# PEER's v rows gathered sixteen to a token, and their products on 32 columns in four column groups

## The chip, the cores and the metric

The kernel runs on one core of a Trainium2 chip. Its metric is the device time of one execution in microseconds, the median of several runs. Everything is float32 except a causal mask added in bfloat16.

## What is computed

A trunk of two layers over 512 tokens of width 1024. Layer 0 is stick-breaking attention (16 heads of 64), layer 1 a sliding-window attention with sinks; both end with their own PEER channel mixer, which the change is about:

```python
q = (xt @ w_query).reshape(T, PEER_HEADS, 2, PEER_HALF)
sc = jnp.einsum('thpc,hpnc->thpn', q, sub_keys)
...
expert = i1 * PEER_KEYS + i2          # (T, 8 heads, 16)
gate = jax.nn.softmax(cand_s, axis=-1)
...
h = jnp.einsum('cd,chkd->chk', xc, expert_u[ec])
coef = (gc * jax.nn.gelu(h.astype(jnp.float32))).astype(xc.dtype)
return jnp.einsum('chk,chkd->cd', coef, expert_v[ec])
```

Each of the 512 tokens picks 16 experts for each of 8 heads. For each pick, a row of expert_u (1024 numbers, 4 KB) is multiplied with the token to one number, a gelu and a gate turn it into a coefficient, and the row of expert_v with this coefficient is added to the token.

## The kernel before, in words

Tokens are worked on in two halves of 256, two tiles of 128 each. PEER runs in four **stages** (layer 0 first half, second half, layer 1 first half, second half) of 16 **units**, a unit being one head of one tile: 64 units in all, each in a **slot** of its own. In the slots of the first three stages numbered 2, 3, 5, 6, 8, 9, 11 and 12 (PAIR_SLOTS) the attention of the next stage is worked on beside it, one pair of heads in each: these are the pair slots. Stage 0 carries stick-breaking pairs, stages 1 and 2 sliding-window pairs. Every even slot also has the scores of the next head (score_head). Before the first slot the first half's layer 0 attention runs alone (the first 214 us).

In slot n four engines work on different units, each through a program of its own written out by hand:

- **POOL** (GpSimd, L407 to L425) issues gathers, alternately one of u for unit n and one of v for unit n-1, sixteen of each. A gather brings 128 rows of 4 KB, one to a partition: number k brings to partition p the row of token p's k-th expert. The lists of expert numbers are four units deep. Each ring (u_ring, v_ring) has 8 slots; a gather waits until the tile 8 before it was used.
- **VectorE** (slot, L1199 and on) copies the unit's tokens into x_cur (L1147), multiplies each landed tile of u rows with it and sums (products, L1151), chooses the experts of unit n+1 (choose_halves, choose_pairs, choose_experts), does the steps of the attention pair between these, and ends with the argument of the gelu. Behind the first product of slot n stand coefficients(n-1), the additions of the pair before (add_output, L1015), and add_unit(n-2) (L1159), which adds the PSUM banks acc to h when TensorE is done with unit n-2.
- **ScalarE** (ACT) starts a slot with unit_diag(n-1): it waits for coef and for the end of unit n-2 on TensorE, and writes sixteen diagonal matrices, the identity times a column of coefficients (L584). Then come its copies for the scores and the pair, the gate, and the exponential of the gelu (L577).
- **TensorE** (unit, L843 to L853, called as v_rows in its slot, L908 and on) multiplies, for each of the sixteen tiles of v rows, the diagonal 128x128 matrix with each half of the tile (512 columns) and adds them all up in the two banks acc. One float32 product is two weight loads and two MATMUL records, so a tile takes four records. The products of unit n-1 are dealt out over slot n: in a pair slot in bursts of 2, 4, 2, 2, 2, 2 and 2 tiles between the parts of the pair, and in other slots 2, 2, 2 and 10, with the scores behind the fourth. At the head of the slot they wait for h_added, for acc to have been added (acc_added) and for the diagonals.

The inner part of unit reads:

```python
for c in range(HALVES):
    ins = pe.matmul(acc[c][:], diag[:, k, :], v_ring[:, k % SLOTS, c * BANK:(c + 1) * BANK],
                    start=(k == 0), stop=(k == TOPK - 1), skip_group_check=True)
ins.then_inc(v_slots_free, 1)
```

The bank t_own (t_bank in the trace) serves the transposes and outputs of attention. SyncE loads weights ahead by semaphores.

## Time and profile before

| | us |
|---|---|
| median of 3 runs | 3328.84 |
| lowest and highest | 3321.53, 3332.86 |
| the profiled execution's own time | 3333.91 |
| its span, first to last instruction | 3332.2 |
| TensorE busy | 2815.1 |
| VectorE busy | 2290.3 |
| GpSimd (POOL) busy, issuing gathers | 1939.5 |
| ScalarE busy | 706.2 |

A line of the timeline gives the start and the length in us, the engine, the line of the kernel, the operation, what it writes and reads, the shape and how many instructions are merged; in brackets the idle time of the engine ahead of it and what ended it. "128*64" in a product is 128 rows of the array by 64 columns (output rows). PEld is TensorE's weight load. The length of a record includes its way through the array, which the next record overlaps, so that the distance of starts, not the length, tells its cost. PEclk is the granted clock of TensorE, 1.00 for 2.4 GHz.

### The profile page before, as it was taken

The page shows a single profiled execution, that of the slowest core. Times are in us where ns is not written, and L with a number is a line of the kernel's source. Part 1 is how long each engine was busy: PE and PEld are TensorE (multiplying, and loading weights), DVE is VectorE, ACT ScalarE, POOL GpSimd, SP SyncE. Part 2 cuts the span into 40 slices and gives each one's busy share as a digit, 9 for nine tenths or more (in the row PEclk, how much of TensorE's full clock was granted, in tenths as well). Part 3 has the DMA queues.
Part 4 walks back from the last instruction along what each step waited for, and adds up shares of the span by engine and source line. Part 5 has one row for each costly group of instructions (what it writes and reads, how often), then busy time and mean ns, then how long its engine had stood idle before and what let it go on. Part 6 is the DMA issues. An engine that isn't in the chain of part 4 may idle for free.

```text
span 3332.2 us, 29636 instructions
## 1 busy us (share of the span) xinstructions
PE 2815.1 (84%) x8792; PEld 1466.5 (44%) x8792; DVE 2290.3 (69%) x5520; ACT 706.2 (21%) x2026; POOL 1939.5 (58%) x2079
## 2 busy tenths in 40 slices
PE   8948999999988888888888889788888778887887
PEld 6734455554533444354443344444444333333333
DVE  2357676777777577767787767677768767777773
ACT  2222222222312122221221222222222111111111
POOL 0026565656576556645567646565657667667675
PEclk9969999999999899999999999999999999999999
DMA  5369999999999899989999989998989999999998
GB/s 149 103 222 396 336 387 338 368 348 386 353 404 406 316 331 367 383 311 335 371 374 406 406 311 349 375 380 283 388 313 395 407 406 406 405 394 407 389 408 332
DMA packets 411086, 1178.61 MB, mean 354 GB/s; under 512 B 36656, under 2 KB 139056, under 8 KB 410928
## 3 DMA queue, kind: packets, MB, share of 16 engines
q0 software_dynamic: 294912, 1073.87, 83.6%
q1 hardware_dynamic: 116016, 102.85, 10.1%
q8 instruction: 73, 1.20, 0.1%
q14 instruction: 85, 0.70, 0.1%
HBM read 1172.38 MB, written 4.19 MB: 353 GB/s over the span
## 4 chain that ended last, share of the span: by engine, by line
PE 54%; DVE 17%; DMA 12%; POOL 7%; issue 6%; ACT 3%; DVEq 0%; SPq 0%; ACTq 0%; POOLq 0%
PE acc L852 30%; DMA u_ring<-in_peer_u,expert 11%; PE qk_bank L683 9%; DVE u_ring L1151 5%; POOL v_ring L424 4%; POOL u_ring L424 3%; PE vo_bank L690 2%; PE z_bank L734 1%; DVE h L1159 1%; PE vo_bank L812 1%; PE vo_bank L840 1%; PE vo_bank L753 1%; PE t_bank L702 1%; PE qk_bank L769 1%; PE vo_bank L702 1%
## 5 line engine op out<-in xcount | busy, mean ns | idle before, releaser
L852 PE MATMUL acc<-v_ring,diag 128*128 128x512 f32 x4096 | 1947.4, 623 | 295.2 <-DMA v_ring<-in_peer_v,expert 117.8
L1151 DVE CUSTOM_DVE_ANT_0 u_ring<-u_ring,x_cur 128x1024 f32<-128x1024 f32 x1024 | 1222.4, 1218 | 351.1 <-DMA u_ring<-in_peer_u,expert 334.0
L424 POOL DMA_INDIRECT v_ring<-in_peer_v,expert x1024 | 967.9, 945 | 838.5 <-PE acc L852 592.8
L852 PEld LDWEIGHTS acc<-v_ring,diag 128*128 128x128 f32 x4096 | 779.8, 198 | 1364.9 <-issue 935.3
L424 POOL DMA_INDIRECT u_ring<-in_peer_u,expert x1024 | 968.4, 946 | 536.4 <-issue 262.3
L584 ACT ACTIVATE diag<-ident,coef 128x128 f32<-128x128 f32 x1024 | 306.2, 387 | 368.2 <-PE acc L852 272.3
L683 PE MATMUL qk_bank<-peer_xT,w_pq 128*128 128x256 f32 x1024 | 230.0, 383 | 0.7 <-ACT peer_xT L463 0.7
L683 PEld LDWEIGHTS qk_bank<-peer_xT,w_pq 128*128 128x128 f32 x1024 | 194.7, 193 | 26.9 <-ACT peer_xT L463 1.1
L577 ACT ACTIVATE gelu_exp<-g 128x16 f32<-128x16 f32 x64 | 13.5, 212 | 831.6 <-DVE g L1168 831.4
L1159 DVE TENSOR_TENSOR h<-acc,h 128x512 f32<-128x512 f32 x128 | 82.3, 685 | 129.2 <-PE acc L852 129.2
L1024 DVE TENSOR_TENSOR_SCAN work<-work 128x128 f32<-128x128 f32 (+1 forms) x64 | 52.7, 824 | 98.0 <-ACT work L490 97.2
L1151 DVE DVE_READ_ACCUMULATOR2_ANT hid<- 128x1 f32 x1024 | 85.1, 83 | 0.0
L777 PE MATMUL t_bank<-ident,work 128*128 128x128 f32 x40 | 12.7, 442 | 80.1 <-DVE work L1052 80.1
L1147 DVE COPY x_cur<-xn 128x1024 f32<-128x1024 f32 x64 | 78.6, 1228 | 0.1
L690 PE MATMUL vo_bank<-w_v,attn_xT 128*128 128x128 f32 x640 | 76.6, 276 | 0.0
L690 PEld LDWEIGHTS vo_bank<-w_v,attn_xT 128*128 128x128 f32 x640 | 74.3, 192 | 1.7 <-issue 1.2
L1015 DVE TENSOR_TENSOR h<-z_bank,h 128x512 f32<-128x512 f32 x24 | 16.6, 692 | 84.6 <-PE t_bank L702 84.6
L1015 DVE TENSOR_TENSOR h<-t_bank,h 128x512 f32<-128x512 f32 x32 | 21.9, 684 | 70.8 <-PE acc L702 70.8
L563 ACT ACTIVATE pqT<-qk_bank 128x512 f32<-128x512 f32 x32 | 19.1, 597 | 209.8 <-PE qk_bank L683 209.8
L769 PEld LDWEIGHTS qk_bank<-w_queries,attn_xT 128*128 128x128 f32 x512 | 59.4, 192 | 5.7 <-issue 5.7
L683 PE MATMUL qk_bank<-attn_xT,w_queries 128*128 128x256 f32 x256 | 60.2, 390 | 0.7 <-ACT attn_xT L463 0.7
L769 PE MATMUL qk_bank<-w_queries,attn_xT 128*128 128x128 f32 x512 | 59.8, 275 | 0.0
(173 smaller groups left out, 2214.4 us busy)
## 6 DMA issues: line engine op xcount, KB each, us to landing
w_pq<-in_peer_w_query SPq DMA_DIRECT2D x32, 1024.0 KB, 7.9
u_ring<-in_peer_u,expert POOLq DMA_INDIRECT x1024, 8.8
v_ring<-in_peer_v,expert POOLq DMA_INDIRECT x1024, 8.7
w_queries<-in_sb_w_qkv SPq DMA_DIRECT2D x16, 512.0 KB, 7.1
w_k<-in_sb_w_qkv SPq DMA_DIRECT2D x16, 512.0 KB, 5.2
w_v<-in_sb_w_qkv SPq DMA_DIRECT2D x16, 512.0 KB, 4.5
wo<-in_sb_w_o SPq DMA_DIRECT2D x16, 512.0 KB, 5.3
w_queries<-in_sw_w_qkv SPq DMA_DIRECT2D x4, 2048.0 KB, 26.9
```

Source lines behind the costliest of these rows:

```text
L424: pool.indirect_dma_start(ring[:, slot, :], None, table.rearrange("l e d -> (l e) d"), bass.IndirectOffsetOnAxis(ap=rows, axis=0), element ...
L584: act.activation(diag[:, k, :], ident[:], ACT.Copy, scale=coef[:, k:k + 1]).then_inc(diag_ready, 1)
L683: ins = pe.matmul(dst, w[:, k, :], xT[:, k, :], start=(k == 0), stop=(k == KC - 1))
L690: ins = pe.matmul(dst[:, n * P:(n + 1) * P], xT[:, k, n * P:(n + 1) * P], w[:, k, :], start=(k == 0), stop=(k == KC - 1))
L702: ins = pe.matmul(banks[c], oT[:, n * P:(n + 1) * P], wo[:, c * BANK:(c + 1) * BANK], start=True, stop=True)
L769: ins = pe.matmul(qk_bank[:, n * P:(n + 1) * P].rearrange("p (a c) -> p a c", a=2), attn_xT[:, k, n * P:(n + 1) * P], heads[:, k, :, i - G ...
L852: ins = pe.matmul(acc[c][:], diag[:, k, :], v_ring[:, k % SLOTS, c * BANK:(c + 1) * BANK], start=(k == 0), stop=(k == TOPK - 1), skip_grou ...
L1015: ins = dve.tensor_tensor(part, banks[c], part, ALU.add)
L1024: dve.tensor_tensor_scan(left[:, u % 2, BANK - w:BANK][:, ::-1], fail[:, u % 2, 0:w][:, ::-1], fail[:, u % 2, 0:w][:, ::-1], 1.0, ALU.mult ...
L1147: step(dve.tensor_copy(x_cur[:], xn[:, tile_of(n), :]))
L1151: dve.tensor_tensor_reduce(row, row, x_cur[:], 1.0, 0.0, ALU.mult, ALU.add, hid[:, n % 2, k:k + 1]).then_inc(u_slots_free, 1)
L1159: ins = dve.tensor_tensor(part, acc[c][:], part, ALU.add)
```

## The change

A gather of v rows now brings the rows of 8 tokens, 16 to a token: partition 16 a + k of gather o holds the k-th expert's row of token 8 o + a. Its product therefore writes 8 token rows only, within the group of 32 rows to which these tokens belong: the weights are a 128x32 matrix (weight), with the coefficient of partition 16 a + k in the column of its token and zeros elsewhere (row_mask times row_coef), and the product writes 32 rows of acc, in one of four column groups. Consecutive gathers go to different groups (octet_of), and the two halves of a gather follow each other in the same group. Unit totals, the number of products, their 512 moving columns and the dealing out over the slot stay as they were.

To have expert numbers and coefficients in this order, both are turned by small products: VectorE spreads them (picked_rep from picked, coef_rep from coef, each with a 0/1 pattern), TensorE multiplies them with another pattern (rows: one product for the coefficients of unit n-1, two added up for the expert numbers of unit n, all into t_own, ahead of the slot's first v_rows), and ScalarE copies both out (row_expert, row_coef) before it makes the sixteen weights. TensorE waits for these copies before t_own is used for other things. The list of expert numbers for u becomes two units deep, cand_rest gets memory of its own, and VectorE makes the patterns at the start from the identity. The diff (declarations of semaphores and blank lines left out):

```diff
@@ -36,6 +36,9 @@
 UNITS = PEER_HEADS * NT
 ALL_UNITS = STAGES * UNITS
 HEADS = STAGES * PEER_HEADS
+GROUPS = 4
+GROUP_ROWS = P // GROUPS
+OCTET = P // TOPK
 PAIR_SLOTS = [2, 3, 5, 6, 8, 9, 11, 12]
 NORM_SLOT = 1
 TURN_SLOT = 13
@@ -76,6 +79,11 @@
     s, j = divmod(n, UNITS)
     head = PEER_HEADS * s + j // 2 + 1
     return head if j % 2 == 0 and head < HEADS else None
+
+
+def octet_of(k):
+
+    return GROUPS * (k % GROUPS) + k // GROUPS
 def build(nc, x, sb_norm, sb_w_qkv, sb_w_o, sw_norm, sw_w_qkv, sw_q_gain, sw_k_gain, sw_sinks, sw_w_o,
@@ -162,14 +170,14 @@
         half_idx = sb("half_idx", [P, 2, TOPK], U32)
         half_idx_f = sb("half_idx_f", [P, 2, TOPK])
         cand = sb("cand", [P, TOPK, TOPK])
+        cand_rest = sb("cand_rest", [P, TOPK * TOPK])
         cand_top = sb("cand_top", [P, TOPK])
         cand_idx = sb("cand_idx", [P, TOPK], U32)
         place = sb("place", [P, 2, TOPK], U32)
         place_f = sb("place_f", [P, 2, TOPK])
         onehot = sb("onehot", [P, 2, TOPK, TOPK])
-        cand_rest = onehot[:, 0, :, :].rearrange("p a b -> p (a b)")
         picked = sb("picked", [P, 2, TOPK])
-        expert = sb("expert", [P, 4, TOPK], U32)
+        expert = sb("expert", [P, 2, TOPK], U32)
         neg_best = sb("neg_best", [P, 1])
         gate = sb("gate", [P, 2, TOPK])
         gate_sum = sb("gate_sum", [P, 2])
@@ -180,7 +188,18 @@
         g3 = sb("g3", [P, TOPK])
         gelu_exp = sb("gelu_exp", [P, TOPK])
         coef = sb("coef", [P, TOPK])
-        diag = sb("diag", [P, TOPK, P])
+
+
+
+        in_octet = sb("in_octet", [P, OCTET])
+        octet_is = sb("octet_is", [P, 2, TOPK])
+        row_token = sb("row_token", [P, OCTET])
+        row_mask = sb("row_mask", [P, GROUPS, GROUP_ROWS])
+        picked_rep = sb("picked_rep", [P, 2, OCTET, TOPK])
+        coef_rep = sb("coef_rep", [P, OCTET, TOPK])
+        row_expert = sb("row_expert", [P, 2, TOPK], U32)
+        row_coef = sb("row_coef", [P, TOPK])
+        weight = sb("weight", [P, TOPK, GROUP_ROWS])
         acc = [ctx.enter_context(nc.psum_tensor(f"acc{c}", [P, BANK], F32)) for c in range(HALVES)]
...
...
@@ -433,10 +457,13 @@
                         if k == 0:
                             pool.wait_ge(expert_ready, n + 1)
                         pool.wait_ge(u_slots_free, TOPK * n + k + 1)
-                        gather(peer_u, u_ring, k % SLOTS, expert[:, n % 4, k:k + 1], n, u_landed)
+                        gather(peer_u, u_ring, k % SLOTS, expert[:, n % 2, k:k + 1], n, u_landed)
                     if m >= 0:
+                        o = octet_of(k)
+                        if k == 0:
+                            pool.wait_ge(row_expert_ready, m + 1)
                         pool.wait_ge(v_slots_free, TOPK * m + k + 1)
-                        gather(peer_v, v_ring, k % SLOTS, expert[:, m % 4, k:k + 1], m, v_landed)
+                        gather(peer_v, v_ring, k % SLOTS, row_expert[:, m % 2, o:o + 1], m, v_landed)
         CONSTS = 6 + SW_HEADS
@@ -576,12 +603,23 @@
                 act.wait_ge(gelu_arg_ready, n + 1)
                 act.activation(gelu_exp[:], g3[:], ACT.Exp).then_inc(gelu_exp_ready, 1)
-            def unit_diag(n):
-
-                act.wait_ge(coef_ready, n + 1)
+            def row_experts(n):
+
+                if n >= 2:
+                    act.wait_ge(v_slots_free, TOPK * (n - 1) + SLOTS)
+                act.wait_ge(rows_done, n + 1)
+                act.activation(row_expert[:, n % 2, :], t_own[:, TOPK:2 * TOPK], ACT.Copy).then_inc(row_expert_ready, 1)
+
+            def unit_weights(n):
+
                 act.wait_ge(v_slots_free, TOPK * n + SLOTS)
+                act.wait_ge(rows_done, n + 2)
+                act.activation(row_coef[:], t_own[:, 0:TOPK], ACT.Copy).then_inc(row_coef_ready, 1)
+                act.wait_ge(row_coef_ready, n + 1)
                 for k in range(TOPK):
-                    act.activation(diag[:, k, :], ident[:], ACT.Copy, scale=coef[:, k:k + 1]).then_inc(diag_ready, 1)
+                    o = octet_of(k)
+                    act.activation(weight[:, o, :], row_mask[:, o % GROUPS, :], ACT.Copy,
+                                   scale=row_coef[:, o:o + 1]).then_inc(weight_ready, 1)
             act.sem_inc(kv_stored, CREDIT)
             act.wait_ge(const_ready, CONSTS)
@@ -622,8 +660,9 @@
                 s, j = divmod(n, UNITS)
                 p = s + 1
                 i, head = pair_in(n), head_in(n)
+                row_experts(n)
                 if n >= 1:
-                    unit_diag(n - 1)
+                    unit_weights(n - 1)
                 if p < STAGES and s and j == NORM_SLOT:
                     act.wait_ge(acc_added, UNITS * s)
...
@@ -841,16 +880,31 @@
                                         pqT[:, half, t * P:(t + 1) * P], keysT[:, half, :], start=True, stop=True)
                 ins.then_inc(score_done, 1)
+            def rows(n):
+
+                if n >= 1:
+                    pe.wait_ge(coef_rep_ready, n)
+                    ins = pe.matmul(t_own[:, 0:TOPK], coef_rep[:].rearrange("p a k -> p (a k)"), octet_is[:, 1, :],
+                                    start=True, stop=True)
+                if n < ALL_UNITS:
+                    pe.wait_ge(picked_rep_ready, n + 1)
+                    for half in range(2):
+                        ins = pe.matmul(t_own[:, TOPK:2 * TOPK], picked_rep[:, half, :, :].rearrange("p a k -> p (a k)"),
+                                        octet_is[:, half, :], start=(half == 0), stop=(half == 1))
+                ins.then_inc(rows_done, 1)
+
             def unit(n, k0, k1):
                 if k0 == 0:
                     pe.wait_ge(acc_added, n)
                 for k in range(k0, k1):
                     pe.wait_ge(v_landed[k % SLOTS], 16 * (2 * n + k // SLOTS + 1))
-                    pe.wait_ge(diag_ready, n * TOPK + k + 1)
+                    pe.wait_ge(weight_ready, n * TOPK + k + 1)
+                    g = k % GROUPS
                     for c in range(HALVES):
-                        ins = pe.matmul(acc[c][:], diag[:, k, :], v_ring[:, k % SLOTS, c * BANK:(c + 1) * BANK],
-                                        start=(k == 0), stop=(k == TOPK - 1), skip_group_check=True)
+                        ins = pe.matmul(acc[c][g * GROUP_ROWS:(g + 1) * GROUP_ROWS, :], weight[:, octet_of(k), :],
+                                        v_ring[:, k % SLOTS, c * BANK:(c + 1) * BANK], start=(k < GROUPS),
+                                        stop=(k >= TOPK - GROUPS), skip_group_check=True)
                     ins.then_inc(v_slots_free, 1)
             pe.sem_inc(v_slots_free, SLOTS)
@@ -916,12 +970,17 @@
                     if m >= 0:
                         unit(m, k0, k1)
+
+                if n >= 1:
+                    pe.wait_ge(row_expert_ready, n)
+                    pe.wait_ge(row_coef_ready, n - 1)
                 if before is not None:
                     pe.wait_ge(h_added, NT * (PAIRS * p + before) + 1 + CREDIT)
                 if p < STAGES and s and j == NORM_SLOT + 1:
                     pe.wait_ge(xT_ready, 2 * NT * (2 * s + 3))
                 if p < STAGES and j == TURN_SLOT + 1:
                     pe.wait_ge(xT_ready, 2 * NT * (2 * p + 2))
+                rows(n)
                 v_rows(0, 2)
                 if before is not None:
                     pe.wait_ge(h_added, NT * (PAIRS * p + before) + 2 + CREDIT)
@@ -932,6 +991,8 @@
                         pe.wait_ge(scores_ready, head + 1)
                     v_rows(4, 6)
                     if p < STAGES and (s and j == NORM_SLOT or j == TURN_SLOT):
+                        pe.wait_ge(row_expert_ready, n + 1)
+                        pe.wait_ge(row_coef_ready, n)
                         if j == NORM_SLOT:
                             norm(2 * s + 2, p)
                         else:
@@ -947,6 +1008,9 @@
                         score_head(head)
                     z0(p, i, 1)
                     v_rows(6, 8)
+                    pe.wait_ge(row_expert_ready, n + 1)
+                    if m >= 0:
+                        pe.wait_ge(row_coef_ready, n)
                     transpose0(p, i, 0)
                     z0(p, i, 2)
                     if head is not None:
@@ -971,6 +1035,8 @@
                     if head is not None:
                         pe.wait_ge(q_copied, i + (PAIRS * (p % 2) + 1))
                         score_head(head)
+                    pe.wait_ge(row_expert_ready, n + 1)
+                    pe.wait_ge(row_coef_ready, n)
                     transpose_heads1(p, i)
                     v_rows(6, 8)
                     z1(p, i, 0)
@@ -990,6 +1056,8 @@
             for n in range(ALL_UNITS):
                 slot(n)
+            pe.wait_ge(row_expert_ready, ALL_UNITS)
+            rows(ALL_UNITS)
             unit(ALL_UNITS - 1, 0, TOPK)
@@ -1122,7 +1190,7 @@
                 step(dve.tensor_tensor(cand[:], spread(half_top[:, 0, :], 2, [P, TOPK, TOPK]),
                                        spread(half_top[:, 1, :], 1, [P, TOPK, TOPK]), ALU.add))
                 dve.wait_ge(gate_ready, n)
-                top16(cand[:].rearrange("p a b -> p (a b)"), cand_rest, cand_top[:], cand_idx[:], step)
+                top16(cand[:].rearrange("p a b -> p (a b)"), cand_rest[:], cand_top[:], cand_idx[:], step)
                 dve.tensor_scalar(neg_best[:], cand_top[:, 0:1], -1.0, None, ALU.mult).then_inc(best_ready, 1)
             def choose_experts(n):
@@ -1137,8 +1205,13 @@
                                        slot_no[:].unsqueeze(1).unsqueeze(1).broadcast_to(shape), ALU.is_equal))
                 step(dve.tensor_tensor(onehot[:], onehot[:], spread(half_idx_f[:], 2, shape), ALU.mult))
                 step(dve.tensor_reduce(picked[:], onehot[:], AX_X, ALU.add))
-                dve.scalar_tensor_tensor(out=expert[:, n % 4, :], in0=picked[:, 0, :], scalar=float(KEYS),
+                dve.scalar_tensor_tensor(out=expert[:, n % 2, :], in0=picked[:, 0, :], scalar=float(KEYS),
                                          in1=picked[:, 1, :], op0=ALU.mult, op1=ALU.add).then_inc(expert_ready, 1)
+                dve.wait_ge(rows_done, n)
+                shape = [P, 2, OCTET, TOPK]
+                dve.tensor_tensor(picked_rep[:], spread(picked[:], 2, shape),
+                                  in_octet[:].unsqueeze(1).unsqueeze(3).broadcast_to(shape),
+                                  ALU.mult).then_inc(picked_rep_ready, 1)
             def products(n, k0, k1):
@@ -1176,14 +1249,27 @@
                 step(dve.tensor_scalar(g1[:], gelu_exp[:], HUGE, 1.0, ALU.min, ALU.add))
                 step(dve.reciprocal(g2[:], g1[:]))
                 step(dve.tensor_tensor(g1[:], hid[:, n % 2, :], g2[:], ALU.mult))
-                dve.wait_ge(diag_ready, n * TOPK)
-                dve.scalar_tensor_tensor(out=coef[:], in0=g1[:], scalar=inv_gate[:], in1=gate[:, n % 2, :],
-                                         op0=ALU.mult, op1=ALU.mult).then_inc(coef_ready, 1)
+                step(dve.scalar_tensor_tensor(out=coef[:], in0=g1[:], scalar=inv_gate[:], in1=gate[:, n % 2, :],
+                                              op0=ALU.mult, op1=ALU.mult))
+                dve.wait_ge(rows_done, n + 1)
+                shape = [P, OCTET, TOPK]
+                dve.tensor_tensor(coef_rep[:], spread(coef[:], 1, shape), spread(in_octet[:], 2, shape),
+                                  ALU.mult).then_inc(coef_rep_ready, 1)
             dve.sem_inc(u_slots_free, SLOTS)
             dve.sem_inc(h_added, CREDIT)
             dve.memset(left[:, :, BANK:BANK + 1], 1.0).then_inc(dve_set, 1)
-            dve.wait_ge(dve_set, 1)
+            dve.memset(row_mask[:], 0.0).then_inc(dve_set, 1)
+            dve.wait_ge(const_ready, CONSTS)
+            dve.tensor_reduce(in_octet[:], ident[:].rearrange("p (o a) -> p a o", a=OCTET), AX_X, ALU.add).then_inc(dve_set, 1)
+            dve.tensor_reduce(octet_is[:, 1, :], ident[:].rearrange("p (o a) -> p o a", a=OCTET), AX_X,
+                              ALU.add).then_inc(dve_set, 1)
+            dve.tensor_reduce(row_token[:], ident[:].rearrange("p (a k) -> p a k", k=TOPK), AX_X, ALU.add).then_inc(dve_set, 1)
+            dve.wait_ge(dve_set, 5)
+            dve.tensor_scalar(octet_is[:, 0, :], octet_is[:, 1, :], float(KEYS), None, ALU.mult).then_inc(dve_set, 1)
+            for q in range(GROUPS):
+                dve.tensor_copy(row_mask[:, q, q * OCTET:(q + 1) * OCTET], row_token[:]).then_inc(dve_set, 1)
+            dve.wait_ge(dve_set, 6 + GROUPS)
             norm(0, 0, 0, attn_gain_landed, 16)
             for i in range(PAIRS):
                 for u in range(STEPS):
@@ -1254,7 +1340,7 @@
                 if n == UNITS - 1:
                     dve.wait_ge(small_landed, 48)
-                    done = 1
+                    done = 6 + GROUPS
                     dve.memset(sw_score[:, :, 0, 0:P], MASKED).then_inc(dve_set, 1)
                     dve.memset(prob[:, :, 0, 0:P], 0.0).then_inc(dve_set, 1)
                     dve.tensor_scalar(qk_gain[:, 0, :], qk_gain[:, 0, :], SCALE, None, ALU.mult).then_inc(dve_set, 1)
```

## Rows read from the trace of the kernel before

**Rows 1.** The page: span, busy shares, transfers in slices of a fortieth of the span
```profile
span 3332.2 us, 29636 instructions
PE 2815.1 (84%) x8792; PEld 1466.5 (44%) x8792; DVE 2290.3 (69%) x5520; ACT 706.2 (21%) x2026; POOL 1939.5 (58%) x2079
...
GB/s 149 103 222 396 336 387 338 368 348 386 353 404 406 316 331 367 383 311 335 371 374 406 406 311 349 375 380 283 388 313 395 407 406 406 405 394 407 389 408 332
```

**Rows 2.** Windows: slots 3, 4, 19, 53; last three columns PEclk, DMA share, GB/s
```profile
340.20:396.00 55.80, 52.14 (x192) 28.98 (x191) 39.99 (x90) 15.72 (x39) 29.71 (x32) 1.00 0.93 340
396.00:448.20 52.20, 48.62 (x148) 25.47 (x147) 33.69 (x83) 9.23 (x27) 32.77 (x35) 1.00 0.98 364
1154.20:1211.60 57.40, 45.78 (x134) 22.72 (x133) 40.18 (x102) 13.09 (x39) 30.15 (x32) 0.86 0.84 301
2830.10:2872.10 42.00, 32.16 (x66) 11.84 (x64) 31.57 (x79) 5.40 (x19) 31.63 (x35) 0.96 1.03 410
```

**Rows 3.** Timeline of TensorE, last slot and tail: start, length, instructions, idle before
```profile
3260.86 7.13 PE L852 MATMUL acc<-v_ring,diag 128*128 128x512 f32 x16 [3.17 <-DVE h L1159]
...
3296.67 1.98 PE L852 MATMUL acc<-v_ring,diag 128*128 128x512 f32 x4 [0.58 <-DMA v_ring<-in_peer_v,expert]
3300.03 27.73 PE L852 MATMUL acc<-v_ring,diag 128*128 128x512 f32 x64 [1.38 <-ACT diag L584]
```

**Rows 4.** Timeline of TensorE in slot 3, a pair slot of stage 0
```profile
350.02 1.02 PE L702 MATMUL z_bank<-wo,oT 128*128 128x512 f32 x2
...
353.46 3.60 PE L852 MATMUL acc<-v_ring,diag 128*128 128x512 f32 x8
...
368.90 3.73 PE L690 MATMUL vo_bank<-w_v,attn_xT 128*128 128x128 f32 x32
372.47 7.03 PE L852 MATMUL acc<-v_ring,diag 128*128 128x512 f32 x16
379.43 0.91 PE L734 MATMUL z_bank<-kv_mem,qT 64*128 64x384 f32 x2
```

**Rows 5.** The page: the gathers' queue and their issue
```profile
q0 software_dynamic: 294912, 1073.87, 83.6%
...
L424 POOL DMA_INDIRECT v_ring<-in_peer_v,expert x1024 | 967.9, 945 | 838.5 <-PE acc L852 592.8
```

**Rows 6.** Timeline of TensorE in slot 20, around a product of 64 output rows
```profile
1214.09 0.87 PE L812 MATMUL vo_bank<-attnT,kv_mem 128*64 128x128 f32 x6
1214.89 3.70 PE L852 MATMUL acc<-v_ring,diag 128*128 128x512 f32 x8
1218.43 1.02 PE L702 MATMUL z_bank<-wo,oT 128*128 128x512 f32 x2
```

**Rows 7.** Line L852 (ns min/median/max), and the weight loads of L812
```profile
L852 PEld LDWEIGHTS acc<-v_ring,diag x4096: 186/190/338, 252.6 to 3326.7; 128*128 128x128 f32 x196
L852 PE MATMUL acc<-v_ring,diag x4096: 592/592/1222, 252.7 to 3327.2; 128*128 128x512 f32 x196
...
L812 PEld LDWEIGHTS vo_bank<-attnT,kv_mem 128*64 128x64 f32 x224 | 27.2, 152 | 26.9 <-issue 19.6 <-ACT attnT L543 7.2
```

**Rows 8.** Timeline of TensorE in slot 21, a pair slot of stage 1
```profile
1285.76 0.69 PE L777 MATMUL t_bank<-ident,work 128*128 128x128 f32 x2 [5.66 <-DVE work L1052]
...
1299.86 0.48 PE L801 MATMUL t_bank<-ident,work 128*128 128x128 f32 x1 [2.09 <-DVE work L1086]
```

**Rows 9.** Timeline of all engines at the edge after slot 21
```profile
1320.05 1.29 DVE L1159 TENSOR_TENSOR h<-acc,h 128x512 f32<-128x512 f32 x2 [3.86 <-PE acc L852]
1320.11 4.78 ACT L584 ACTIVATE diag<-ident,coef 128x128 f32<-128x128 f32 x16 [9.65 <-PE acc L852]
...
1321.44 3.67 PE L852 MATMUL acc<-v_ring,diag 128*128 128x512 f32 x8 [1.43 <-ACT diag L584]
```

**Rows 10.** Groups of instructions, shapes kept apart: small ones of VectorE and ScalarE
```profile
L577 ACT ACTIVATE gelu_exp<-g 128x16 f32<-128x16 f32 x64 | 13.5, 212 | 831.6 <-DVE g L1168 831.4
...
L1122 DVE TENSOR_TENSOR cand<-half_top 128x256 f32<-128x256 f32 x64 | 27.0, 422 | 0.2 <-DVE half_idx L1096 0.2
```

More of the change, by code:

```diff
@@ L260, in build @@
         expert_ready = sem("expert_ready")
+        picked_rep_ready = sem("picked_rep_ready")
+        coef_rep_ready = sem("coef_rep_ready")
+        rows_done = sem("rows_done")
+        row_expert_ready = sem("row_expert_ready")
+        row_coef_ready = sem("row_coef_ready")
         tops_ready = sem("tops_ready")
@@ L268, in build @@
         coef_ready = sem("coef_ready")
-        diag_ready = sem("diag_ready")
+        weight_ready = sem("weight_ready")
         acc_added = sem("acc_added")
@@ L662, in _ @@
                 unit_gelu(n)
-            unit_diag(ALL_UNITS - 1)
+            unit_weights(ALL_UNITS - 1)
         @block.tensor
```

## The prediction

> **What bounds the kernel now.** I read the page first. TensorE is busy 84% of the span, but the GB/s line swings between 283 and 408 once the gathers run [rows 1]: two regimes under one average. So I cut the PEER part into slots (a slot starts where VectorE copies a row of tokens into x_cur) and read the busy time of single slots [rows 2]. Without an attention pair, in the last stage, a slot lasts 42.0 us at 410 GB/s. There the transfers are the bound. With a pair, a slot lasts 55.8 us at 340 GB/s with TensorE busy 52.1 us (stage 0), or 57.4 us at 301 GB/s with TensorE busy 45.8 us (stage 1). The slot after two pairs lasts 52.2 us with TensorE busy 48.6 us. The last quarter of the span, without pairs, holds 389 to 408 GB/s up to the tail [rows 1].
>
> The order of TensorE's work shows both regimes. In the last stage each gathered tile is used as it lands: four records, then 0.58 us idle for the next DMA, 13 times in the slot printed; only after the slot's edge (3.17 us idle) is there a burst of 16 records [rows 3]. In a pair slot there is no such gap: the bursts stand shoulder to shoulder with the attention work [rows 4]. A record's pitch is (353.46 - 350.02) / 8 = 0.43 us, so a gather costs 4 x 0.43 = 1.72 us. The tail is 64 records in 27.73 us after the last coefficients [rows 3]. POOL spends 592.8 us waiting for TensorE to free v slots [rows 5]. So a faster product can help only in some 35 slots (slots 2 to 12 of stage 0, 2 to 13 of stages 1 and 2) and in the tail.
>
> **The change, part by part.**
>
> *Transfers.* Still 2048 indirect gathers of 128 rows of 4 KB. The q0 line must stay at 1073.87 MB and POOL's issues at 945 ns each [rows 5]. Cost nothing. Which rows share a gather changes; no row tells what that is worth, and I take 0.
>
> *One record.* 128x32 weights against 128 columns moving over 512. The nearest row is the product with 64 output rows (L812): six records start 0.80 us before the next group, against 32 full-width ones in 3.57 us (0.11 each) [rows 4, 6]. So narrow output doesn't shorten a record: pitch stays 0.43.
>
> *Overlap of records.* This is the disputed term. Consecutive gathers now use different columns of the array and different rows of PSUM; the two halves of one gather use the same. If records of disjoint columns can run together, in order, only the last record of a gather and the first of the next can pair: three pitches in place of four for every neighbour pair in a burst. Bounds: 0 (no row shows two products at once) and 0.43 us saved per neighbour pair. I take 0.43: the row nearest to it is the weight load, 190 ns, which runs wholly under the record ahead of it since the pitch is 0.43 [rows 4, 7], so the engine does run what it need not serialise. Beside it, the Trainium skill (TensorE: Matmul & The Clock Gate, Part 3, Measured speedup vs the span model) reports 2.38x for three column tiles of 32; no row here shows it.
> Neighbour pairs, from v_rows: a pair slot of stage 0 has bursts of 2, 4 and five of 2 gathers = 9, 3.9 us. A pair slot of stages 1 and 2 waits 5.66 us for VectorE's head norms ahead of its gathers 6 to 15, and 2.09 us behind gathers 8 and 9 [rows 8]; what is won ahead of those is lost in them, which leaves 4 = 1.7 us. A slot like 4 or 10 has bursts of 4 and 12 = 14, 6.0 us. The tail has 15 = 6.4 us.
>
> *Going in and out of the narrow tiling.* Behind the L812 group the six records take 0.80 where 6 x 0.11 = 0.67 is due, +0.13; the eight L852 records after it take 3.54 where 3.43 is due, +0.11, its first load being exposed; 16 records ahead of a 64-row product take 6.96 where 6.87 is due, +0.09 [rows 4, 6]. I take 0.1 into 32 columns (a short load) and 0.2 out to full width. A stage 0 pair slot: 4 new entries, 3 cheaper by 0.08, 6 exits = 1.4 us. Stages 1 and 2 behind their wait: 0.7. A slot like 4: 0.6. The Trainium skill says the same in words (TensorEngine Tiling (Array Packing), Key Properties: a change of mode drains the engine); by that rule alone, with no overlap, the change would only lose.
>
> *The slot's edge.* Before: TensorE's last record, then VectorE's add of acc (1.29 us) beside ACT's first diag, and the next product 1.43 us later [rows 9]. After: coefficients spread (128 elements, under the 0.42 us of 256 [rows 10]; in these slots long done), three small products (6 records, 0.85 us with the exit, +0.2 us to the end), two ACT copies of 16 columns (0.21 us each [rows 10], the second issued behind the first), the first weight (0.2 us), semaphores: about 1.9 us. The 1.3 us add hides most of it: +0.5 us. In slots bound by transfers the edge grows from 3.17 to some 4.2 us; it costs nothing, because 13 x 0.58 = 7.5 us idle follow. Without that cover: 27 slots x 1 = 27 us, kept for the range. Queued behind ACT's two new waits are the copies of scores and projections; ACT's 16 weights take 16 x 0.2 instead of 4.78 us [rows 9], which pays it back. On TensorE the small products stand behind the h_added wait and ahead of gathers 0 and 1, so all of the slot is queued behind them; its later waits before t_own is used, and VectorE's on rows_done, are for work done long before.
>
> *VectorE.* picked_rep (256 elements, 0.42 [rows 10]) stands ahead of the head norms: 0.4 us in stage 1 and 2 pair slots. Elsewhere VectorE has slack (31 of 42 us busy [rows 2]). The masks at the start: 1 us beside the loads of x, nothing.
>
> **Sum.** Stage 0: 8 pair slots x (3.9 - 1.4 - 0.5) = 16; slots 4 and 10: 2 x (6.0 - 0.6 - 0.5) = 10; 7 and 13 partly starved of data: 2 x 2 = 4. Stages 1 and 2: 16 x (1.7 - 0.7 - 0.5 - 0.4) = 2; 4 x 4.9 = 20; 4 x 2 = 8. Together 60 us. The slots behind these bursts already run near 400 GB/s [rows 1], so a fifth is given back: 48. Tail 6.4 - 0.5 = 6. Total -54 us. The profiled execution took 3333.9 us (span 3332.2), 5 above the median of 3328.8; so 3280 against it, **3275** as a median, -1.6%.
>
> **Rivals.**
> A. *No overlap* (0.30). Each record keeps its place, as every row of before has it; then only the switches and the edge are left: stage 0 pair slots 8 x 1.9 = 15, those of stages 1 and 2 16 x 1.6 = 26, other bound slots 12 x 0.9 = 11, a fifth absorbed: +42 us, 3371. This is the slower side; it decides as soon as fewer than about four in ten neighbours overlap. For: no row shows two products at once. Against: loads do overlap.
> B. *Overlap, but absorbed* (0.13). The gain in pair slots of stages 1 and 2 goes into the waits for the head norms, that of stage 0 into waits for VectorE and ScalarE between the bursts, and the transfers take back the rest: 3320 to 3335. For: 57.4 - 45.8 = 11.6 us without a product in such a slot [rows 2]. Against: stage 0 and the slots after pairs are TensorE's.
> C. *Weight loads exposed* (0.03). If a load waits for the products in its columns, +0.11 us per record, 64 records: 7 us in each of 35 slots, with A 3371 + 245 = 3616. The six narrow records of L812 at 0.13 with loads of 152 ns [rows 6, 7] speak against it. The Trainium skill (the same page, Part 3, The mechanism) has loads overlap only where the row groups differ, which would give this; the trace disagrees.
> D. *The clock* (0.03). If products on 32 columns leave the granted clock at its lower level (1.2 GHz; a record of up to 1222 against 592 ns occurs [rows 7]), a gather takes 3.4 us, 55 us a slot, above 42: over 1000 us more. Mean clock now 0.96 in such slots [rows 2].
> E. *It doesn't do what it says* (0.01): same time, 3329.
> My forecast has 0.50.
>
> **Range and chances.** 0.3% is about what a measurement can tell from no change. Low end: no give-back and the early neighbours of stages 1 and 2 kept (16 x 5 x 0.43 = 34): 3229, say 3235. High end: A, plus half the uncovered edge: 3390. Faster: the forecast's 0.50 and a bit of B, 0.52; within 0.3%: the rest of B and E, 0.12; slower: A, C, D, 0.36.
>
> **What would show it.** Right: L852's pitch over a burst of gathers 1.3 us per gather in place of 1.72 and the tail near 21 us; idle between four-record groups in the last stage still there; slots 4 and 10 shorter by 5 us. Wrong by A: tail still 27.7 us. Wrong by C or D: records at 0.55 us pitch, or PEclk at 5.

## The result and the profile after

The changed kernel takes 3210.65 us (median of 4 runs, 3203.03 to 3213.2) against 3328.52 for the kernel before: a ratio of 0.9644, 95% interval 0.962 to 0.9668. That is 118 us less, where 54 were forecast, and below the range of 3235 to 3390.

The page of the changed kernel, in the order of [rows 1] and [rows 5] (L905 is the v product, L448 the gathers):

```profile
span 3210.9 us, 30888 instructions
...
PE 2407.8 (75%) x9176; PEld 1076.9 (34%) x9176; DVE 2332.6 (73%) x5657; ACT 641.2 (20%) x2154; POOL 1947.3 (61%) x2079
...
GB/s 154 105 197 393 384 399 390 397 397 395 393 406 406 320 366 375 392 337 368 373 393 407 396 327 387 364 372 331 387 379 406 407 406 406 406 406 404 384 408 361
...
q0 software_dynamic: 294912, 1073.87, 86.2%
...
L905 PE MATMUL acc<-v_ring,weight 128*32 128x512 f32 x4096 | 1433.1, 668 | 395.9 <-DMA v_ring<-in_peer_v,row_expert 326.8
L448 POOL DMA_INDIRECT v_ring<-in_peer_v,row_expert x1024 | 974.4, 952 | 721.9 <-PE acc L905 461.2
```

In the kernel before, the same products stood on the page as:

```profile
L852 PE MATMUL acc<-v_ring,diag 128*128 128x512 f32 x4096 | 1947.4, 623 | 295.2 <-DMA v_ring<-in_peer_v,expert 117.8
```

As many records and bytes as before, but the products hold TensorE for 1433 us where they held it for 1947, and the slices of stage 0 (fourth to eleventh), which lay between 336 and 396 GB/s, now lie between 384 and 399. POOL's wait for v slots fell from 592.8 to 461.2 us.

Windows of the same four slots as in [rows 2], 3, 4, 19 and 53 (last three columns granted clock, DMA share, GB/s):

```profile
334.20:385.70 51.50, 45.62 (x202) 23.54 (x201) 40.87 (x93) 15.43 (x41) 31.72 (x32) 0.87 1.02 386
385.70:434.40 48.70, 37.60 (x141) 16.01 (x140) 34.45 (x85) 6.22 (x25) 36.80 (x40) 1.00 1.02 393
1099.90:1150.30 50.40, 32.81 (x140) 14.12 (x138) 40.80 (x105) 12.07 (x41) 30.10 (x32) 0.80 0.96 347
2716.70:2757.60 40.90, 30.08 (x71) 7.13 (x70) 31.96 (x80) 4.38 (x21) 29.61 (x33) 0.92 1.03 410
```

Slot 3 went from 55.8 to 51.5 us, 4 from 52.2 to 48.7, 19 from 57.4 to 50.4; slot 53, bound by transfers, from 42.0 to 40.9. Slot lengths, added up from one copy into x_cur to another (L1220): slots 2 to 13 went from 633.6 to 584.0 us (-49.6), 18 to 29 from 634.5 to 600.6 (-34), 34 to 45 from 622.9 to 591.2 (-32), the last slot with its tail from 75.9 to 68.2 (-8); all others together are 2 us longer. The places are those of the forecast, the sizes not.

Why, the timeline of TensorE shows. First a pair slot of stage 0, gathers 2 to 5 and on, where [rows 4] had 16 records in 7.03 us and 8 in 3.6:

```profile
357.93 1.94 PE L905 MATMUL acc<-v_ring,weight 128*32 128x512 f32 x16
...
363.10 3.51 PE L905 MATMUL acc<-v_ring,weight 128*32 128x512 f32 x8
...
382.18 1.92 PE L905 MATMUL acc<-v_ring,weight 128*32 128x512 f32 x8
```

Four gathers take as long as one, and so do two. Their records don't pair up at the ends. The starts of the single records in the burst at 357.93 show it: four start within 0.04 us (357.93 to 357.97), the next four at 358.38 to 358.42, then four at 358.81 to 358.85 and four at 359.24 to 359.28, and only these last four free v slots. So each gather's four records run at their 0.43 us, and the four gathers, each in its column group, run side by side. (The 3.51 us are a burst of two gathers at the lower clock, see the last section.) Where gathers come one at a time there is nothing to overlap, and the last stage looks as in [rows 3], four records and some 0.65 us idle:

```profile
3134.52 1.90 PE L905 MATMUL acc<-v_ring,weight 128*32 128x512 f32 x4 [0.67 <-DMA v_ring<-in_peer_v,row_expert]
```

The head of a slot, all engines (compare [rows 9]):

```profile
1252.72 0.40 PE L887 MATMUL t_bank<-octet_is,coef_rep 128*128 128x16 f32 x2
1252.88 1.29 DVE L1232 TENSOR_TENSOR h<-acc,h 128x512 f32<-128x512 f32 x2 [2.32 <-PE acc L905]
...
1254.43 2.09 PE L905 MATMUL acc<-v_ring,weight 128*32 128x512 f32 x8 [0.86 <-ACT weight L621]
```

From the first small product to the first v product are 1.71 us, the whole of the added chain; VectorE's add of acc, which must come first anyway, covers 1.45 of them. And in stages 1 and 2 TensorE waits longer for the head norms (L816 here, L777 in [rows 8]): 8.60 us in slot 21 where it was 5.66, and 109.8 us over the 16 pair slots where it was 80.1. In slot 21 VectorE works almost without a pause up to them:

```profile
1225.82 0.66 PE L816 MATMUL t_bank<-ident,work 128*128 128x128 f32 x2 [8.60 <-DVE work L1120]
1226.41 3.64 PE L905 MATMUL acc<-v_ring,weight 128*32 128x512 f32 x8
```

### The profile page after: what moved, and what is told of

Read it like the earlier page. It is cut to its first block, busy times and chain, and to the rows that moved or that the text cites. A ratio compares the mean times of both kernels' runs of the same rounds, so it can differ in the third digit from the quotient of the medians.

```text
span 3210.9 us, 30888 instructions
## 1 busy us (share of the span) xinstructions
PE 2407.8 (75%) x9176; PEld 1076.9 (34%) x9176; DVE 2332.6 (73%) x5657; ACT 641.2 (20%) x2154; POOL 1947.3 (61%) x2079
## 3 DMA queue, kind: packets, MB, share of 16 engines
q0 software_dynamic: 294912, 1073.87, 86.2%
## 4 chain that ended last, share of the span: by engine, by line
PE 33%; DMA 26%; DVE 22%; issue 9%; POOL 8%; ACT 2%; DVEq 0%; ACTq 0%; SPq 0%; POOLq 0%
DMA u_ring<-in_peer_u,expert 20%; PE acc L905 12%; DVE u_ring L1224 8%; PE qk_bank L722 7%; DMA v_ring<-in_peer_v,row_expert 6%; POOL v_ring L448 4%; POOL u_ring L448 4%; PE vo_bank L729 2%; DVE x_cur L1220 1%; PE vo_bank L851 1%; PE t_bank L840 1%; PE vo_bank L879 1%; DVE h L1232 1%; DVE top L1141 1%; PE z_bank L773 1%
## 5 line engine op out<-in xcount | busy, mean ns | idle before, releaser
L905 PE MATMUL acc<-v_ring,weight 128*32 128x512 f32 x4096 | 1433.1, 668 | 395.9 <-DMA v_ring<-in_peer_v,row_expert 326.8
L1224 DVE CUSTOM_DVE_ANT_0 u_ring<-u_ring,x_cur 128x1024 f32<-128x1024 f32 x1024 | 1225.0, 1217 | 440.9 <-DMA u_ring<-in_peer_u,expert 426.4
L448 POOL DMA_INDIRECT v_ring<-in_peer_v,row_expert x1024 | 974.4, 952 | 721.9 <-PE acc L905 461.2
L448 POOL DMA_INDIRECT u_ring<-in_peer_u,expert x1024 | 969.7, 947 | 528.4 <-issue 268.1
L905 PEld LDWEIGHTS acc<-v_ring,weight 128*32 128x32 f32 x4096 | 325.6, 117 | 1320.5 <-DMA v_ring<-in_peer_v,row_expert 709.5
L621 ACT ACTIVATE weight<-row_mask,row_coef 128x32 f32<-128x32 f32 x1024 | 223.9, 306 | 2.1
L887 PE MATMUL t_bank<-octet_is,coef_rep 128*128 128x16 f32 x128 | 25.7, 277 | 123.4 <-DVE coef_rep L1256 123.4
L816 PE MATMUL t_bank<-ident,work 128*128 128x128 f32 x40 | 11.7, 413 | 109.8 <-DVE work L1120 109.8
L611 ACT ACTIVATE row_expert<-t_bank 128x16 uint32<-128x16 f32 x64 | 11.7, 183 | 360.0 <-PE t_bank L892 360.0
L887 PEld LDWEIGHTS t_bank<-octet_is,coef_rep 128*128 128x128 f32 x128 | 20.5, 202 | 178.0 <-issue 178.0
L1220 DVE COPY x_cur<-xn 128x1024 f32<-128x1024 f32 x64 | 78.5, 1227 | 0.1
L840 PE MATMUL t_bank<-ident,work 128*128 128x128 f32 x112 | 29.5, 405 | 48.1 <-DVE work L1154 48.1
```

The source lines that it names most:

```text
L448: pool.indirect_dma_start(ring[:, slot, :], None, table.rearrange("l e d -> (l e) d"), bass.IndirectOffsetOnAxis(ap=rows, axis=0), element ...
L621: act.activation(weight[:, o, :], row_mask[:, o % GROUPS, :], ACT.Copy, scale=row_coef[:, o:o + 1]).then_inc(weight_ready, 1)
L840: ins = pe.transpose(t_own[:, n * WIN + b * P:n * WIN + (b + 1) * P], prob[:, a, n, b * P:(b + 1) * P], ident[:])
L887: ins = pe.matmul(t_own[:, 0:TOPK], coef_rep[:].rearrange("p a k -> p (a k)"), octet_is[:, 1, :], start=True, stop=True)
L905: ins = pe.matmul(acc[c][g * GROUP_ROWS:(g + 1) * GROUP_ROWS, :], weight[:, octet_of(k), :], v_ring[:, k % SLOTS, c * BANK:(c + 1) * BANK] ...
L1220: step(dve.tensor_copy(x_cur[:], xn[:, tile_of(n), :]))
```

## Experiments: what overlaps

Theory S now is: each column group is a chain of its own at 0.43 us a record, and chains of different groups run side by side. Rivals: the narrow weights or the order of the rows (N), or the pairing in order of the prediction (O).

**Four gathers in a row in the same group.** Rows, lists, weights and narrow products stay; only which octet comes when:

```diff
 def octet_of(k):
-    return GROUPS * (k % GROUPS) + k // GROUPS
+    return k
...
-                    g = k % GROUPS
+                    g = k // GROUPS
```

(start and stop follow: the first and the last gather of each group.)

> Everything of the changed kernel, but gather k takes octet k, so that four gathers in a row write the same column group. Theory S (each column group of 32 runs its own chain of records at 0.43 us, and gathers of different groups run side by side): a burst of two gathers in a pair slot takes 3.5 us again instead of 1.76, the burst of gathers 2 to 5 takes 3.5 instead of 1.8 (its two halves are in two groups), and the time lies at 3290 to 3350 us. Rival N (narrow weights or the order of the gathered rows bring the gain, whatever the groups): stays at 3211.

Measured: 3335.03 us, ratio 1.0015 (1.0003 to 1.0028). The whole gain is gone, with the narrow weights and the rows gathered sixteen to a token in place: N is out. The timeline of this kernel, at gathers 2 to 5 and then 6 and 7:

```profile
369.47 5.37 PE L905 MATMUL acc<-v_ring,weight 128*32 128x512 f32 x16
...
378.02 3.62 PE L905 MATMUL acc<-v_ring,weight 128*32 128x512 f32 x8
```

Two gathers of one group take their 3.5 us. Gathers 2 to 5 change groups between 3 and 4 and take 5.3 us: three times 1.72, not two. The starts of their single records show four at 0.43 us from each other, then eight in pairs, then four again. Gather 4 runs beside 3, but not beside 2: gather 3, which must wait for 2, holds up what is queued behind it. So these products are taken up in the order of the program, gather by gather, and chains run side by side only if neighbours in the queue differ. That speaks for dealing the groups round robin. The time lies inside the 3290 to 3350 expected, though the 3.5 us that I gave this burst were wrong.

This kernel keeps a part of the overlap, wherever a burst crosses from one group to the next: the burst of gathers 2 to 5 takes 5.37 us for 7.03 at full width, and the 64 records of the tail 22.57 for 27.73. The kernel that would have none of it, one column group of 128 with all of the rearranging kept, has no time: its row_mask needs 8192 bytes of SBUF a partition, and 8000 were left. What the rearranging costs by itself is therefore not measured.

**The halves apart.** For each two gathers, first halves and then second halves:

```diff
-                for k in range(k0, k1):
-                    pe.wait_ge(v_landed[k % SLOTS], 16 * (2 * n + k // SLOTS + 1))
...
+                for k, c in [(kk + d, c) for kk in range(k0, k1, 2) for c in range(HALVES) for d in range(2)]:
+                    if c == 0:
+                        pe.wait_ge(v_landed[k % SLOTS], 16 * (2 * n + k // SLOTS + 1))
```

> The changed kernel with the products of each two gathers in the order first halves, second halves. Theory S: the order makes no difference, a burst of two takes 1.76 us, the time is 3205 to 3225 us (the first gather of two is freed a little later). Rival O, the theory of the prediction (records start in order, only neighbours of different groups pair up): more neighbours of different groups, so a burst of two falls from 3.0 us to below, and the time by 20 us or more against the changed kernel.

Measured: 3211.54 us, 0.9632 (0.9613 to 0.965), no change against 0.9644; bursts of two gathers at 1.91 us in the timeline, as with the halves in a row. The records of one gather queue up in their group without keeping the next gather out, so rival O, the prediction's own picture, is wrong. One thing differs: the granted clock of this kernel is 0.87 to 0.88 in all four runs, where the change has 0.914 to 0.919 (0.87 against 0.94 in the last stage). Its time is the same all the same; why the clock is lower is not shown.

**Two groups of 64 columns** (GROUPS = 2, eight octets each):

> The changed kernel with two column groups of 64. Theory S: a burst of two gathers takes 1.76 us as with four groups, a burst of four 3.5 instead of 1.8; as most bursts in pair slots are of two, the time is 3211 to 3240 us. Rival: if more than two groups in flight carry the gain, 3260 or more.

Measured: 3221.38 us, 0.9668 (0.965 to 0.9687). The same burst of gathers 2 to 5 now takes 3.70 us, and 8 records 1.94:

```profile
352.98 3.70 PE L906 MATMUL acc<-v_ring,weight 128*64 128x512 f32 x16
...
368.35 1.94 PE L906 MATMUL acc<-v_ring,weight 128*64 128x512 f32 x8
```

There are as many chains side by side as groups. The third and fourth group are worth some 11 us here (the intervals overlap), since most bursts hold two gathers.

## Experiments: where the rest of the gain went

The v products hold TensorE for 514 us less (1947.4 - 1433.1); TensorE's whole busy time fell by 407 (2815.1 - 2407.8), as there are small products more and the clock is lower; and the kernel gained 118. The theories: transfers set the slots without pairs (D), and VectorE's chain sets the sliding-window pair slots (V).

**More work on VectorE**, by making the copy into x_cur (1.23 us) twice, in one kernel in the 24 pair slots, in the other in the 16 slots of the last stage (with the condition n // UNITS == STAGES - 1):

```diff
                     step(dve.tensor_copy(x_cur[:], xn[:, tile_of(n), :]))
+                    if pair_in(n) is not None:
+                        step(dve.tensor_copy(x_cur[:], xn[:, tile_of(n), :]))
```

> The changed kernel with 1.23 us more on VectorE in each of the 24 pair slots (the copy of the tokens into x_cur made twice). Theory V (behind the change VectorE's chain sets the pair slots of stages 1 and 2, and transfers nearly set those of stage 0): 16 slots grow by about 1.2 us, 8 by some 0.3, the time goes up by 15 to 25 us, to 3226 to 3236. Rival P (TensorE still sets the pair slots): at most 5 us more.

> The changed kernel with the same 1.23 us more on VectorE in each of the 16 slots of the last stage, where there are no pairs. Theory D (transfers alone set these): within 4 us of 3211. Rival (VectorE is near the bound there too): 10 to 20 us more.

Measured: 3224.96 us with 29.5 us more in the pair slots, 3213.79 with 19.7 us more in the last stage (ratios 0.9668 and 0.9642, beside 0.9644 of the change). In one profiled execution of each, the extra stands where V says: slots 2 to 13 584.5 against 584.0 us, 18 to 29 +3, 34 to 45 +10, the last stage 0. So VectorE has time to spare in the last stage and in stage 0, as it must have where transfers set the pace (403 GB/s from 2500 to 3100 us, 393 in slots 2 to 13); in stages 1 and 2 its chain sets a part. The total of 14 us is 1 below the 15 to 25 expected, and its interval overlaps that of the change, so the slope of about one half is rough; the +3 us are little, as slots 18 to 29 differ by 2 between the change and the kernel with more work in the last stage, which are alike there.

**The score product first.** VectorE waits 2.89 us for it at 1230.93, while TensorE does gathers 6 and 7 ahead of it:

```diff
-                    v_rows(6, 8)
                     z1(p, i, 0)
+                    v_rows(6, 8)
                     z1(p, i, 1)
```

> The changed kernel with the first score product of a sliding-window pair (z1 of head 0) ahead of gathers 6 and 7 on TensorE, not behind them. Theory V: VectorE's idle time of 2.9 us for that product falls by 1.8 to 3.6 us in each of 16 slots, and the time by 20 to 40 us, to 3170 to 3190. Rival D (transfers take it back): 3200 to 3211.

Measured: 3197.59 us, 0.9593 (0.9561 to 0.9624): 13 us less, outside both the 20 to 40 us less expected and the rival's 3200 to 3211, and its interval just touches that of the change. VectorE's wait for the first score product falls only from 24.9 to 18.1 us over the eight slots of stage 1: the product still stands behind the transposes and ScalarE's copies, for which TensorE waits 8.7 us over the 16 slots.

**Without the copy into x_cur**, the products reading the tokens from xn in SBUF:

```diff
-                    step(dve.tensor_copy(x_cur[:], xn[:, tile_of(n), :]))
...
-                    dve.tensor_tensor_reduce(row, row, x_cur[:], 1.0, 0.0, ALU.mult, ALU.add,
+                    dve.tensor_tensor_reduce(row, row, xn[:, tile_of(n), :], 1.0, 0.0, ALU.mult, ALU.add,
```

> The changed kernel without the copy of the tokens into x_cur: VectorE's products read the tokens from xn. Theory V: 1.23 us less on VectorE in each of 64 slots is worth some 1.2 us in the 16 pair slots of stages 1 and 2, little in stage 0, nothing elsewhere: 3180 to 3195. Rival: the product (1218 ns) gets slower with both operands in SBUF; 0.1 us more each is 1.6 us a slot and takes the gain back, or more.

Measured: 3252.7 us, 0.9766 (0.9735 to 0.9797), 42 us slower than the change, and for another reason than the rival's. The page of this kernel:

```profile
L1221 DVE CUSTOM_DVE_ANT_0 u_ring<-u_ring,xn 128x1024 f32<-128x1024 f32 x1024 | 1237.7, 1225 | 547.9 <-DMA u_ring<-in_peer_u,expert 534.9
L448 POOL DMA_INDIRECT u_ring<-in_peer_u,expert x1024 | 1125.2, 1099 | 525.7 <-issue 309.8
L448 POOL DMA_INDIRECT v_ring<-in_peer_v,row_expert x1024 | 1138.6, 1112 | 444.6 <-issue 262.0
```

The product is as quick as ever (1225 against 1217 ns). It is POOL's gathers that take 1.10 us each in place of 0.95. The single records show when: the 1443 issues that run while VectorE multiplies take 1.17 us on average, the 605 others 0.95, and in the changed kernel the 1315 that run beside a product take 0.94. So it is the product with both operands in SBUF that holds them up, and not the missing copy. With 0.30 us between them that is 2.8 us for a u and a v gather, where the transfers need 2.56. Over 600 us of the last stage (2500 to 3100) POOL is busy for 468 us and has 432 such gaps, 598 us together, where in the change it was busy for 415 with 443 gaps: POOL has become the bound.

**Bursts one place earlier** in the sliding-window pair slots, into TensorE's waits:

```diff
+                    v_rows(6, 8)
                     transpose_heads1(p, i)
-                    v_rows(6, 8)
                     z1(p, i, 0)
-                    z1(p, i, 1)
                     v_rows(8, 10)
+                    z1(p, i, 1)
+                    v_rows(10, 12)
...
                     transpose1(p, i, 1)
-                    v_rows(10, 12)
-                    apply1(p, i, 1)
                     v_rows(12, 14)
+                    apply1(p, i, 1)
```

> The changed kernel with every burst of v products in a sliding-window pair slot one place earlier: gathers 6 and 7 ahead of the transposes of the heads (where TensorE waits 3.5 to 12 us for VectorE), 8 and 9 between the two score products, 10 and 11 ahead of the wait for the probabilities, 12 and 13 ahead of the last product of the pair. Theory V+ (TensorE now has idle time in these slots, and what it holds up is VectorE's chain and the v slots that POOL waits for, 131 us in the twelve slots 18 to 29): 25 to 50 us less than 3211, and less than the 3198 of z1 ahead of gathers 6 and 7. Rival D (the transfers take it back): 3195 or more.

Measured: 3164.89 us, 0.9492 (0.9477 to 0.9507): 46 us below the change. POOL's wait for v slots over the whole span falls from 461.2 to 398.6 us. I had put this down to the cheap products. The control is the same order in the kernel **before**, full-width products and all:

> The kernel before, full-width products and all, with the bursts in sliding-window pair slots one place earlier, as in the version at 3165. Theory S (the order pays only where a burst is cheap: at 3.5 us for two gathers an earlier burst delays the attention behind it about as much as it frees v slots): within 20 us of 3330. Rival (the order alone is worth its 46 us, whatever a product costs): 3275 to 3300.

Measured: 3252.74 us, 0.9767 (0.9751 to 0.9784), 77 us less: my theory is wrong and the rival right, more than right. The order pays more where a burst is long: TensorE's wait for the head norms falls by 55 us here (80.1 to 25.0) and by 43 behind the change (109.8 to 67.3), and POOL's wait for v slots by 102 (592.8 to 490.5) and by 63. The granted clock rose as well, from about 0.952 to about 0.967; what that is worth in the 77 us is not separated. Of the two steps, order and column groups, 77 and 118 us alone make 165 together, so they overlap by some 30 us.

**A filler for the clock**: eight products into t_own (ident by dist, 3.4 us) ahead of transpose_heads1 in the 16 slots, in the changed kernel and in the one with the earlier bursts.

> The changed kernel with eight products more (16 records of 0.21 us, 3.4 us of work whose result is overwritten) on TensorE where it waits for the head norms in each of the 16 sliding-window pair slots. Theory C (its idle time costs granted clock, 0.88 over these stages after against 0.93 before, and gathers 6 and 7 then take 3.6 instead of 1.8 us ahead of the score product): the clock rises and the time falls by 10 to 25 us. Rival: the clock falls all the same or costs nothing where VectorE is the bound, and the filler is in the way: 3208 to 3235.

> Both: bursts one place earlier and the filler ahead of the transposes of the heads. With theory C some 5 to 15 us below the kernel with the earlier bursts alone; with its rival the same or above.

Measured: 3204.2 us, 0.9612 (0.9597 to 0.9628), against 0.9644 (0.962 to 0.9668); and 3158.88 us, 0.9483 (0.947 to 0.9496), against 0.9492. The mean clock rose from 0.914 to 0.926 and from 0.921 to 0.929. Both times are 6 us lower, where 10 to 25 and 5 to 15 were expected, and both intervals overlap those without the filler: a cost of the clock is not shown, and if there is one it is small. The kernel with the halves apart says the same: its clock was 0.88 and it was no slower.

**Gathers dealt between the projections of stage 0**, on top of the last:

> The version at 3159 with gathers 2 to 5 of a stick-breaking pair slot dealt out between the three projections, two behind the first and two behind the second, instead of four behind the third. POOL waits 92 us for v slots over stage 0, in spells of up to 8.8 us, at just this place; but transfers there already run at 393 of 409 GB/s, which bounds the gain to 23 us: I expect 5 to 15 us less, 3144 to 3154; if the transfers take it back, the same.

Measured: 3161.63 us, 0.9491 (0.9477 to 0.9504): the same, where 5 to 15 us less were expected. POOL's wait for v slots over stage 0 didn't fall either (98.6 us, 95.0 without this step), so the spells only moved. The best versions, with and without the filler, stand at 3159 and 3165 us, 5% below the kernel before.

## Why the prediction was wrong, step by step

- **What bounds the kernel**: right. TensorE in pair slots and behind them, transfers elsewhere; all of the gain came from there and from the tail, to within 2 us.
- **Transfers**: right, 1073.87 MB, 952 ns an issue, and no gain from the row order (the kernel with four gathers to a group in a row has the new order and none of the gain).
- **One record**: right, 592 ns long and 0.43 us from start to start in its group.
- **Overlap of records**: the step that failed. At 0.43 us for each neighbour pair it was the term that was put too low. I let the last record of a gather share its time with the first of the next, because I took all records to start in the order of the program. They do only within a group; gathers of different groups start their first records within 0.04 us. A neighbour pair saved 1.7 us in a burst of two and not 0.43; a burst of four saved 5.1 us and not 1.3. The upper bound of that term was a picture of the queue, and not worked out from a row; the only bound that rows gave was that a gather can't take less than its own chain. The 2.38x for three column tiles (the Trainium skill, TensorE: Matmul & The Clock Gate, Part 3, Measured speedup vs the span model), set beside the sum and not into it, was the better guide; here four groups gave 7.03 / 1.94 = 3.6x.
- **The pairs counted in stages 1 and 2**: one too many by the code. Gathers 6 to 9 stand ahead of the second wait, which leaves the three pairs of gathers 10 to 15, not four; that is 0.4 us a slot.
- **The sum over it**: with 1.7 us for 0.43, the same sum gives 6 x 1.7 + 5.1 - 1.9 = 13 us in a stage 0 pair slot, 107 us for the eight, and over 250 us in all. It gave 118, for the give-back that I had put at a fifth is over a half: stage 0 came close to what the transfers give (393 GB/s after, 410 in slot 53), and in stages 1 and 2 TensorE's waits for VectorE grew. How the rest divides between these is not shown.
- **In and out of the narrow tiling**: in as taken (0.96 us from 340.72 to 341.68, where 0.86 is due), out at half the price. A burst of two gathers with its switch out takes 1.84 us to the next group (343.52 from 341.68; 1.72 due), so 0.1 for the 0.2 that I took.
- **The slot's edge**: too dear. From the last record's 0.43 us to the next product the chain takes 1.71 us for the 1.9 estimated; before it was 1321.44 - (1316.41 + 8 x 0.43) = 1.6 us, the last burst having started at 1316.41. So +0.1, not +0.5.
- **VectorE**: picked_rep 0.42 us as taken, and the spread coefficients 0.32 us where I had them under 0.42.
- **Tail**: the products behind the last coefficients went from 27.7 to 19.8 us, where near 21 was forecast. The last 40 records take 13.25 us, 1.33 a gather, with a wait of 0.42 us for a landing before them: the gathers' landings set the tail now, and so the full overlap brought only 2 us more there than the forecast.
- **Rivals**: none of them came as written. A has no kernel that tests its price: with the groups in a row the time was 3335, for 3371 forecast, but a part of the overlap is left there, so how much of the difference is that and how much are cheaper switches and edges stays open. The clock fell from 0.95 to 0.91, a mild form of D, but narrow products alone don't do it: with the groups in a row it is 0.94. On C, the Trainium skill (TensorE: Matmul & The Clock Gate, Part 3, The mechanism) has loads overlap only across row groups; all 4096 loads here lie in the same rows, and they run under the products as before: records of one group follow each other at 0.43 us, with a load of 0.11 us for each.

## What to carry to other kernels

Where a product fills only a part of its output rows, lay it out so that neighbours in TensorE's queue write different column groups, round robin: here up to four then took the time of one, and whether the halves of two gathers alternated made no difference. Price such a change by the waits that remain when the engine is gone from them, and ask first whether the order of the queue alone fills those waits: here it was worth 77 us before the change and 46 behind it. A bound of an unknown cost must come from a row; a picture of the hardware is not one.

## What the hardware showed unexpectedly

Four gathers of four records, all 512 columns wide, took 1.94 us in four column groups, 3.70 in two and 7.03 at full width. The Trainium skill (TensorE: Matmul & The Clock Gate, Part 3, The mechanism) has products begin and end strictly in order. The trace disagrees across column groups: in the burst at 357.93 the first records of all four gathers have started by 357.97, while the second record of the first gather starts at 358.38 at the earliest.

The clock is lower behind the change. Three bursts of slot 3, two gathers each, by windows (granted clock in the third column from the end):

```profile
363.10:366.50 3.40, 3.40 (x9) 0.58 (x8) 2.81 (x5) 1.08 (x2) 2.72 (x3) 0.52 1.05 390
376.90:380.20 3.30, 3.30 (x9) 0.54 (x8) 1.77 (x3) 0.38 (x1) 0.00 (x0) 0.53 1.06 394
382.20:384.00 1.80, 1.80 (x9) 0.37 (x8) 1.70 (x3) 0.82 (x3) 0.52 (x1) 1.00 1.00 361
```

Two gathers take 3.5 us at 1.2 GHz and 1.92 at 2.4. Longer idle time is only a part of what goes before: in slot 21 TensorE has waited 8.60 us when the burst at 1226.41 runs at 0.50, but in slot 3 it had waited no longer than 0.96 us at a time before the burst at 363.10. With the groups in a row, the same wait of 0.96 us behind a burst of 5.37 in place of 1.94 was followed by a burst at 1.00. What lowers the clock is open.

And VectorE slows gathers that it has nothing to do with: with both operands of its product in SBUF, POOL's issue went from 0.95 to 1.10 us. The copy into PSUM, which looked like 79 us of waste, is what keeps the transfers fed. The Trainium skill says as much (GPSIMD Engine Reference, 1. Specifications): GpSimd's SBUF interfaces are shared with VectorE, in contention where an instruction has two SBUF inputs; the trace agrees, by 0.15 us a gather.
